# Attention heads in pairs on the two array halves, delta-rule keys left unnormalised, and new step orders

## The diff under test

Four things change.

1. `sA` and `sB` of the odd head now do both heads of a pair, alternating between partitions 0 to 63 and 64 to 127 and writing two banks; the even head's step only takes its bank. `oB` does two heads in one step, into the two partition halves of one bank. `prob`, `mx` and `pT` hold two heads; maxima and reciprocals are taken per pair.
2. Key blocks are no longer squared, summed and scaled. `G` and `kt` use the unnormalised keys. A new VectorE step `kd` reads the diagonal of `G` (a key's squared norm), ScalarE (`kn`) takes its log and its root. The log goes in as a bias of the decay's exponential (`lm`, now one call for each head), the root as a scale of `vtv`.
3. The buffers for two heads (`prob`, `pT`) are placed over others.
4. All four step lists are reordered; `stat`, the sum for the mixer's norm, moves from behind `part:0:1` to ahead of `part:0:0`, and the `rstd` step of ScalarE from behind five splits to the front.

```diff
 PE_WORK = work("""
-part:0:0 part:0:1 stat part:0:2 bkc part:0:3 part:1:0 part:1:1 part:1:2 part:1:3 tail part:3:0 ba
-part:3:1 part:3:2 part:3:3 part:4:0 sB:0 sA:0 part:4:1 part:4:2 part:4:3 part:5:0 dcol part:5:1 ss:4 part:5:2
-ss:5 part:5:3 part:6:0 part:6:1 ss:6 D:1 D:0 part:6:2 ss:7 part:6:3 part:7:0 part:7:1 btok:0 part:7:2 pT:0
...
+stat part:0:0 bkc sA:0 part:0:1 part:0:2 part:0:3 part:1:0 part:1:1 part:1:2 part:1:3 tail sB:0 part:3:0 ba part:3:1
+part:3:2 part:3:3 sA:1 part:4:0 sB:1 part:4:1 part:4:2 part:4:3 part:5:0 part:5:1 dcol part:5:2 part:5:3 D:1 part:6:0
+part:6:1 D:0 part:6:2 part:6:3 part:7:0 btok:0 pT:0 part:7:1 part:7:2 part:7:3 pT:1 D:2 G:2 part:8:0 G:1 btok:1 G:0
...
 ACT_WORK = work("""
-hi:1:0 hi:1:1 hi:2:0 rstd hi:3:0 hi:3:1 hi:4:0 bkv hi:4:1 hi:5:0 tap:2 hi:5:1 gx silu:2 hi:6:0 sq:2 tap:3 hi:6:1
...
+rstd hi:1:0 hi:1:1 bkv hi:2:0 hi:3:0 hi:3:1 hi:4:0 hi:4:1 gx hi:5:0 hi:5:1 tap:2 hi:6:0 hi:6:1 ex:0 tap:3 ex:1 hi:7:0
...
                     elif kind == "G":
-                        pe.wait_ge(*S("qk_normed", keys_normed))
+                        pe.wait_ge(*S("silu_done", keys_ready))
                         heads(step, L, L, k, k)
...
+                    elif kind in ("sA", "sB") and t % 2 == 0:
+                        continue
                     elif kind == "sA":
                         pe.wait_ge(*S("unit_out", max(RANK["out", UNIT_OF[x, 0]] for x in ("kb", "qb"))))
-                        pe.matmul(bank[:, 0:P], bq[r, b, 0:P], bk[r, b, 0:P], start=True, stop=True)
-                        fill(pe.matmul(bank[:, P:3 * P], bq[r, b, P:2 * P], bk[r, b, 0:2 * P], start=True, stop=True), step)
+                        banks = (small(("sA", t - 1)), bank)
+                        for i, r in enumerate(halves_of_rows):
+                            pe.matmul(banks[i][:, 0:P], bq[r, b, 0:P], bk[r, b, 0:P], start=True, stop=True)
+                        for i, r in enumerate(halves_of_rows):
+                            fill(pe.matmul(banks[i][:, P:3 * P], bq[r, b, P:2 * P], bk[r, b, 0:2 * P], start=True, stop=True),
+                                 ("sA", t - 1 + i))
...
                     elif kind == "oB":
-                        wait_drained(pe, ("pT", t))
+                        for i in range(2):
+                            wait_drained(pe, ("pT", 2 * t + i))
...
+                        for to, values, cols, first, last in spans:
+                            for i, r in enumerate(halves_of_rows):
+                                v = slice(64 * (2 * t + i), 64 * (2 * t + i) + 64)
+                                pe.matmul(bank[r, to], values[:, v], pT[i][:, cols], start=first, stop=last)
...
                     elif kind == "lm":
                         wait_drained(act, ("D", t))
-                        me.do(A(lm[0:L, :, 0:L], lm[0:L, :, 0:L], ACT.Exp), "lm_done")
+                        for h in range(H):
+                            me.do(A(lm[0:L, h, 0:L], lm[0:L, h, 0:L], ACT.Exp, bias=gt[0:L, KL, t, h:h + 1]),
+                                  "lm_done" if h == H - 1 else None)
+                    elif kind == "kn":
+                        act.wait_ge(*S("ss_done", 3))
+                        me.do(A(gt[:, KS], gt[:, KS], ACT.Ln, bias=C("eps")))
+                        me.do(A(gt[:, KN], gt[:, KS], ACT.Exp, scale=0.5))
+                        me.do(A(gt[:, KL], gt[:, KS], ACT.Copy, scale=-1.0), "kn_done")
...
+                    elif kind == "kd":
+                        wait_filled(dve, ("G", t))
+                        for h in range(H):
+                            me.do(V.scalar_tensor_tensor(U[0:L, h, 0:L], small(("G", t))[0:L, h * L:(h + 1) * L], 1.0,
+                                                         C("ident", L, L), ALU.mult, ALU.mult,
+                                                         accum_out=gt[0:L, KS, t, h:h + 1]),
+                                  "ss_done" if h == H - 1 else None)
```

More of the change, by code:

```diff
@@ L100 @@
[L100 to L104, removed]
@@ new lines @@
+part:6:1 D:0 part:6:2 part:6:3 part:7:0 btok:0 pT:0 part:7:1 part:7:2 part:7:3 pT:1 D:2 G:2 part:8:0 G:1 btok:1 G:0
+part:8:1 part:8:2 part:8:3 part:9:0 part:9:1 part:9:2 btok:2 part:9:3 ss:0 Y:2:2 oB:0 Y:0:2 Y:1:2 sB:2 Z:0:2 sB:3
+part:10:0 Z:2:2 ss:1 Z:1:2 sA:2 sA:3 part:10:1 Y:2:4 Y:0:4 kt:0 Y:1:4 part:10:2 Z:0:4 ss:2 ss:3 part:10:3 part:11:0
+part:11:1 Z:2:4 pT:2 Y:0:8 Z:1:4 part:11:2 pT:3 QK:2 Y:2:8 Y:1:8 Z:0:8 QK:0 part:11:3 Z:1:8 oB:1 part:12:0 QK:1 Y:0:16
+Z:2:8 Y:1:16 part:12:1 part:12:2 part:12:3 Z:0:16 Y:2:16 part:13:0 Y:0:32 Z:1:16 part:13:1 part:13:2 Z:0:32 Y:1:32
@@ L108 @@
+Z:2:16 part:13:3 Z:1:32 cqk:0 cqx:0 ctok:0 part:14:0 Y:2:32 Y:0:64 Y:1:64 cqk:1 oC:0 cqx:1 part:14:1 Z:1:64 R:0 Z:0:64
+vt:0 part:14:2 vt:2 ctok:1 vn:0 part:14:3 Su:0 oC:1 R:1 vt:1 o:0 kS:1 part:15:0 on:0 vn:1 ctok:2 cqk:2 part:15:1 lc
+part:15:2 cqx:2 part:15:3 Z:2:32 proj:0:0 o:1 oC:2 kS:2 on:1 cm:0 cm:1 proj:1:0 vn:2 cv:0 cv:1 o:2 proj:0:1 kt:1 kt:2
+on:2 R:2 proj:1:1 proj:0:2 proj:1:2 Su:1 proj:0:3 proj:1:3 proj:1:4 proj:0:4 proj:0:5 proj:0:6 proj:1:5 proj:1:6
+proj:0:7 Su:2 proj:1:7
 """)
@@ L115 @@
-y:1:64 oCv:0 silu:5 vtv:0 as:2 hi:15:1 vtv:2 vnv:0 oCv:1 hi:16:0 Suv:0 sh:0 vtv:1 osq:0 sh:1 rno:0 hi:16:1 lcv
-gs vnv:1 hi:17:0 hi:17:1 osq:1 zs oCv:2 z:2:32 rno:1 csq:0 csq:1 vnv:2 crn:0 crn:1 sh:2 osq:2 sh:3 rno:2 ktv:1
-sh:4 sh:5 sh:6 sh:7 ktv:2 hx
+rstd hi:1:0 hi:1:1 bkv hi:2:0 hi:3:0 hi:3:1 hi:4:0 hi:4:1 gx hi:5:0 hi:5:1 tap:2 hi:6:0 hi:6:1 ex:0 tap:3 ex:1 hi:7:0
+hi:7:1 hi:8:0 eD:1 hi:8:1 silu:2 silu:3 tap:0 btv:0 pTv:0 eD:2 pTv:1 silu:0 hi:9:0 btv:1 hi:9:1 kn lm:1 lm:2 lm:0 sq:0
+tap:1 tap:4 btv:2 hi:10:0 rn:0 hi:10:1 oBv:0 hi:11:0 silu:1 rn:1 hi:11:1 sq:1 ktv:0 ex:2 ex:3 hi:12:0 rn:2 rn:3 pTv:2
@@ L118 @@
+tap:5 pTv:3 hi:12:1 swap:0 hi:13:0 hi:13:1 oBv:1 swap:1 hi:14:0 hi:14:1 y:0:32 as:1 z:0:32 y:1:32 as:0 z:1:32 y:2:32
+y:0:64 ed silu:4 y:1:64 hi:15:0 oCv:0 silu:5 vtv:0 hi:15:1 vnv:0 vtv:2 Suv:0 hi:16:0 oCv:1 vtv:1 osq:0 rno:0 hi:16:1
+sh:0 vnv:1 as:2 sh:1 lcv gs hi:17:0 zs hi:17:1 osq:1 z:2:32 oCv:2 rno:1 csq:0 csq:1 vnv:2 crn:0 crn:1 osq:2 sh:2 sh:3
+rno:2 ktv:1 sh:4 sh:5 sh:6 hx ktv:2 sh:7
 """)
 DVE_WORK = work("""
-lo:1:0 lo:1:1 out:0 lo:2:0 lo:3:0 lo:3:1 out:1 out:2 lo:4:0 g1 lo:4:1 out:3 lo:5:0 conv:2:0 conv:2:1 sAv:0 sBv:0
@@ L121 @@
[L121 to L129, removed]
+lo:1:0 out:0 lo:1:1 lo:2:0 lo:3:0 out:1 out:2 lo:3:1 lo:4:0 g1 lo:4:1 out:3 sAv:0 lo:5:0 lo:5:1 g2 sAv:1 sBv:0
+conv:2:0 sBv:1 mx:0 out:4 conv:2:1 lo:6:0 conv:3:1 lo:6:1 pr:0 conv:3:0 lo:7:0 out:5 ndc lo:7:1 lmx:0 out:6 lo:8:0
@@ new lines @@
+lo:8:1 lmx:1 conv:0:0 conv:0:1 kd:2 lmx:2 kd:1 kd:0 lo:9:0 lo:9:1 out:7 U:1 W:1 out:8 U:0 U:2 conv:1:0 W:2 W:0 lo:10:0
+y:2:2 y:0:2 conv:1:1 z:0:2 y:1:2 sBv:2 sBv:3 z:2:2 lo:10:1 sAv:2 z:1:2 sAv:3 y:2:4 y:0:4 lo:11:0 nk:0 mx:1 y:1:4 out:9
+z:0:4 lo:11:1 nk:1 pr:1 lo:12:0 y:0:8 z:2:4 nk:2 nk:3 z:1:4 out:10 aT:2 y:2:8 conv:4:0 z:0:8 y:1:8 aT:0 z:1:8 rotv:0
+lo:12:1 lo:13:0 y:0:16 out:11 z:2:8 aT:1 y:1:16 conv:4:1 z:0:16 out:12 y:2:16 lo:13:1 z:1:16 lo:14:0 conv:5:0 rotv:1
+z:2:16 cqv:0 ctv:0 cqw:0 conv:5:1 lo:14:1 out:13 cqv:1 cqw:1 qd:1 z:0:64 z:1:64 Rv:0 qs:1 ctv:1 lo:15:0 qs:2 lo:15:1
@@ L130 @@
+Rv:1 kSv:1 lo:16:0 out:14 ctv:2 og:0 lo:16:1 out:15 cqv:2 qd:2 cqw:2 lo:17:0 lo:17:1 kSv:2 cmv:0 cmv:1 og:1 cg:0 gg:0
+cg:1 gg:1 zg:0 og:2 zg:1 zg:2 lx Suv:1 Rv:2 res:0 Suv:2
 """)
 POOL_WORK = work("""
-pad:2 pad:3 ug:1 pad:0 ug:0 last:3 pad:1 last:2 last:0 ug:2 pad:4 last:1 pad:5 last:4 sl:0 last:5 sl:1 sl:2 sl:3
-sl:4 sl:5 sl:6 sl:7 store:r2 store:g1 store:btok store:lc store:r1 store:g2
+pad:2 pad:3 ug:1 ug:0 pad:0 last:3 pad:1 last:2 ug:2 pad:4 last:0 last:1 pad:5 last:4 last:5 sl:0 sl:1 sl:2 sl:3 sl:4
@@ L134 @@
+sl:5 sl:6 sl:7 store:r2 store:g1 store:btok store:lc store:r1 store:g2
 """)
@@ L152 @@
             "eD", "lm", "y", "as", "ktv", "vtv", "vnv", "osq", "Suv", "rno", "btv", "oCv", "ug",
-            "lmx", "U", "W", "z", "aT", "qs", "kSv", "og", "zg", "ctv", "cqv", "cqw", "qd", "Rv")
+            "lmx", "kd", "U", "W", "z", "aT", "qs", "kSv", "og", "zg", "ctv", "cqv", "cqw", "qd", "Rv")
 def small_uses():
@@ L193 @@
                  product=22, act_hi_done=22, act_lo_done=22, x_ffn1=8, x_out=4, x_ffn2=8, hi_half=16, lo_half=16,
-                 unit_out=16, pads_zero=1, state_kept=6, tap0_done=6, conv_done=12, last_kept=6, silu_done=6, sq2_done=4,
-                 rn_done=8, qk_normed=8, gates_in=1, gates_act=1, gates_done=1, nd_done=1, ed_done=1, spread=3, eD_done=2,
-                 lm_done=3, tri_done=3, assembled=3, qs_done=2, gn_done=3, rno_used=3, z_done=1, gated=3, maxima=4, exps=4, probs=4,
+                 unit_out=16, pads_zero=1, state_kept=6, tap0_done=6, conv_done=12, last_kept=6, silu_done=6, sq2_done=2,
+                 rn_done=4, qk_normed=4, ss_done=3, kn_done=1, gates_in=1, gates_act=1, gates_done=1, nd_done=1, ed_done=1, spread=3, eD_done=2,
```

(136 more changed lines are left out.)

5 lines of the change are left out of this document (removed).

## The program it belongs to

```python
def l2norm(x):
    return x * lax.rsqrt(jnp.sum(x * x, axis=-1, keepdims=True) + EPS)
...
    x = x + 0.5 * swiglu(rmsnorm(x, norm_ffn1[l]), ...)
    m, st = token_mix(rmsnorm(x, norm_mix[l]), ...)      # w_in, three groups, w_out
    x = x + m
    x = x + 0.5 * swiglu(rmsnorm(x, norm_ffn2[l]), ...)
...
    qa = l2norm(qa.reshape(B_, L, H_A, DK_A)) * DK_A ** -0.5      # DeltaNet
    ka = l2norm(ka.reshape(B_, L, H_A, DK_A))
...
    # gdn_chunk: decay, k k^T, a triangular solve, state update
    a_low = jnp.where(strict, jnp.einsum('bhik,bhjk->bhij', kb, k) * lmask, 0.0)
    sol = lax.linalg.triangular_solve(m, rhs, left_side=True, lower=True, unit_diagonal=True)
...
    # band attention, per head: own chunk and up to 8 before (sample: cache and own)
    s = jnp.einsum('bqhd,bkhd->bhqk', q, kk) * DH_B ** -0.5 + rel_bias[...]
    p = jax.nn.softmax(s, axis=-1)
    o = jnp.einsum('bhqk,bkhd->bqhd', p, vv)
```

## Where the time went without the edit

| what | before |
| --- | --- |
| time, median of 3 | 1383.2 us (1383.18 to 1383.41) |
| profiled execution | 1382.63 us, span 1380.9 us |
| TensorE busy | 1364.8 us (99%) |
| VectorE busy | 816.1 us (59%) |
| ScalarE busy | 672.6 us (49%) |
| granted TensorE clock | 0.996 of full |
| 310 to 330, 330 to 350, 350 to 370, 370 to 390 us: VectorE busy | 17.35, 18.25, 17.29, 18.36 of 20 us |
| one decode score step `sB`, layer 0 | 0.48 us, from 337.33 to 337.81 |
| waits of TensorE, as the view of waits lists them | 3.2 + 1.4 at the start; 2.3 ahead of sums of squares; 1.0 for `aT` |

### One profiled run, no edit

How to read it: one execution, slowest core, us unless ns; L and a number is a source line. 1 busy time by engine, 2 the same in 40 slices (tenths; PEclk the granted TensorE clock), 3 DMA queues, 4 the chain that set the end, 5 groups by cost and what they waited for, 6 DMA issues and landing times.

```text
span 1380.9 us, 25678 instructions
## 1 busy us (share of the span) xinstructions
PE 1364.8 (99%) x10689; PEld 1326.1 (96%) x10689; DVE 816.1 (59%) x1018; ACT 672.6 (49%) x836; POOL 128.6 (9%) x186
## 2 busy tenths in 40 slices
PE   8999999999999999999999999999999999999997
PEld 7999999998999999999999999999989899999997
DVE  4555544578876655554555554446889565555432
ACT  6333334377677533333443334345867764333333
POOL 0200001040003200000120000011300041000010
PEclk9999999999999999999999999999999999999999
DMA  6744445532323544435565444554322344444442
GB/s 198 238 152 152 123 134 156 170 101 85 93 94 94 161 151 152 152 114 147 166 186 184 146 149 125 148 152 141 120 84 75 109 134 147 145 142 140 125 145 79
DMA packets 228012, 190.14 MB, mean 138 GB/s; under 512 B 6093, under 2 KB 225654, under 8 KB 227926
## 3 DMA queue, kind: packets, MB, share of 16 engines
q1 hardware_dynamic: 224992, 181.02, 42.3%
q0 software_dynamic: 2416, 7.55, 1.9%
q10 hardware_dynamic: 518, 0.38, 0.1%
HBM read 184.92 MB, written 5.59 MB: 138 GB/s over the span
## 4 chain that ended last, share of the span: by engine, by line
PE 94%; DVE 3%; ACT 1%; DMA 1%; issue 0%; SPq 0%; POOL 0%; DVEq 0%; ACTq 0%; POOLq 0%
PE psum L716 23%; PE psum L718 22%; PE psum L717 22%; PE psum L872 5%; PE psum L874 5%; PE psum L873 4%; PE psum L817 2%; PE psum L822 1%; PE psum L897 1%; PE psum L899 1%; PE psum L898 1%; DMA raw<-in_w_ffn_gate 1%; PE psum L927 1%; DVE Vn L1821 0%; PE psum L1020 0%; PE psum L972 0%
## 5 line engine op out<-in xcount | busy, mean ns | idle before, releaser
L1155 ACT ACTIVATE whi<-raw 128x2048 fp32r<-128x2048 f32 (+1 forms) x154 | 260.8, 1693 | 533.5 <-PE psum L718 526.7
L716 PE MATMUL psum<-hh,whi 128*128 128x320 f32 x1408 | 437.3, 311 | 3.6 <-DVE wlo L1565 3.2
L1565 DVE TENSOR_TENSOR wlo<-raw,whi 128x2048 fp32r<-128x2048 f32 (+1 forms) x154 | 310.8, 2018 | 218.1 <-ACT whi L1155 218.0
L717 PE MATMUL psum<-hl,whi 128*128 128x320 f32 x1408 | 436.2, 310 | 0.0
L718 PE MATMUL psum<-hh,wlo 128*128 128x320 f32 x1408 | 436.2, 310 | 0.0
L716 PEld LDWEIGHTS psum<-hh,whi 128*128 128x128 f32 x1408 | 265.4, 189 | 5.2 <-DVE wlo L1565 3.4
L717 PEld LDWEIGHTS psum<-hl,whi 128*128 128x128 f32 x1408 | 265.6, 189 | 0.1
L718 PEld LDWEIGHTS psum<-hh,wlo 128*128 128x128 f32 x1408 | 265.3, 188 | 0.0
L716 PE MATMUL psum<-act_hi,whi 128*128 128x320 f32 x704 | 217.9, 309 | 0.0
L717 PE MATMUL psum<-act_lo,whi 128*128 128x320 f32 x704 | 217.4, 309 | 0.0
L718 PE MATMUL psum<-act_hi,wlo 128*128 128x320 f32 x704 | 217.4, 309 | 0.0
(11 more groups left out here) (343 smaller groups left out, 1499.7 us busy)
## 6 DMA issues: line engine op xcount, KB each, us to landing
raw<-in_w_ffn_gate SPq DMA_DIRECT2D x44, 1024.0 KB, 5.2
raw<-in_w_ffn_up SPq DMA_DIRECT2D x44, 1024.0 KB, 5.2
raw<-in_w_ffn_down SPq DMA_DIRECT2D x64, 704.0 KB, 4.6
raw<-in_w_in SPq DMA_DIRECT2D x30, 1024.0 KB, 5.4
raw<-in_w_out SPq DMA_DIRECT2D x8, 1024.0 KB, 5.1
bias_copies<-bias_row POOLq DMA_DIRECT2D x2, 768.0 KB, 6.8
tok<-in_x_prompt SPq DMA_DIRECT2D x2, 512.0 KB
bias<-bias_copies POOLq DMA_DIRECT2D x2, 512.0 KB, 5.3
```

What stands on the lines that cost most here:

```text
L716: pe.matmul(out, wh, hi[:, k0 + k, :], start=start and k == 0, stop=False)
L717: pe.matmul(out, wh, lo[:, slot[k] if slot else k0 + k, :], start=False, stop=False)
L1155: ins = A(whi[:, slot_of(u), 0:n], raw[:, u % RAW, 0:n], ACT.Copy)
L1565: V.tensor_tensor(wlo[:, s, 0:n], raw[:, u % RAW, 0:n], whi[:, s, 0:n].bitcast(F32), ALU.subtract).then_inc(lo_done, 1)
```

## On the chip

Run time stayed within half a per cent, up by 0.39%.

The changed kernel takes 1388.65 us (median of 6, 1386.85 to 1390.26) against 1383.31 us (median of 6, 1382.99 to 1384.42): ratio 1.0039, 95% interval 1.0029 to 1.0050. It is slower by 5.3 us.

A forecast was written before the change was run, and what follows sets the result against it. TensorE, busy 1364.8 of 1380.9 us, was taken as the bound. Gains of about 9 us a layer, against 2.8 us of standstill and 1.5 of new waits, left about 5 a layer, 10 in all: 1373 us, range 1366 to 1381.

The forecast's parts named there:

- four sums of squares fewer: On TensorE, four of eight sums of squares leave each layer, at 0.65 us each: 2.6 us a layer gained.
- heads in pairs: Attention score and output steps on TensorE, 10 us a layer for four heads: pairing saves slightly less than half, 4.5 us.
- fewer switches between projection and small steps: On TensorE, switching less often between projection pieces and the mixer's small steps gives perhaps 1 us a layer.
- The stop at the norm's sum: Ahead of the input projection's first piece, TensorE should stand still for 2.8 us a layer, awaiting the norm's statistics.
- I allow 1.5 us a layer for new waits.: Middle of the mixer: VectorE takes on diagonal products and loses key scaling; 1.5 us a layer allowed for new waits.
- The way to a slower kernel: VectorE bounds mid-mixer: 7 us a layer more waits at pairs' softmax and triangular solves, about 1387 us; slower: chance 0.05.

## Afterwards

### Why the prediction was wrong

**The main cause.** The kernel became slower because TensorE, which had been busy 99% of the time, now stops for 2.8 us at the start of each mixer and for 3.1 us in its middle, and in the profiled execution runs at half clock behind three of these four stops. With two edits to the changed kernel, the norm's sum put back behind two pieces of the projection and one table load in place of three ahead of the first use of the key norms' logarithm, it took 1375.2 us: 13.4 us below the changed kernel's 1388.65, and 8.0 below the kernel before. The waits of TensorE in the two mixers fell with it from 13.7 to 6.2 us.

**The bound was read rightly, the gain put too high.** TensorE's own small steps set the time where nothing stops it. Forecast: about 8 us a layer (2.6 from four sums of squares fewer, 4.5 from heads in pairs, 1 from fewer switches between projection and small steps). Measured, in a mixer with full clock and its waits taken off: 5.6 us. The pairs gave what they were to give, slightly more: two heads' scores take 0.85 us, two heads' outputs 1.18 and two heads' decode scores 0.48, where one head took 0.85, 1.17 and 0.48, which is 5.0 us a layer. The sums of squares were put too high, 0.65 us each from one that followed a wait; one between two projection pieces of the kernel before costs 0.54 (291.26 to 291.95, less the 0.15 of a matmul's own slot), 2.2 us a layer. That would be 7.2. Where the other 1.5 us went is open; the gain from fewer switches can't be seen by itself.

**The stop at the norm's sum was forecast to the tenth.** The sum now stands ahead of the projection but needs GpSimd's last addition: 2.8 us a layer from GpSimd's row of the kernel before, 2.80 measured in both layers. That it may also cost clock was left out. With the sum alone put back the kernel took 1379.4 us, 9.2 less, of which the stops are 5.6.

**The step that failed: "I allow 1.5 us a layer for new waits."** The other new waits came to about 4 us a layer (4.2 and 3.9). The new steps were weighed by what they add to VectorE's busy time, which hardly changed (816.1 to 813.0 us). Their place in the chain is what counted. Before, the keys' norms were done ahead of `G`, the product of the keys, and the decay's exponential `lm` was ready in time, so every `U`, the matrix for the solve, was done within 4 us of the end of its `G`. Now the norms come out of `G` itself: diagonal, logarithm, `lm` with the logarithm as bias, `U`. The last `G` of a layer's three tiles ended about 320.4 us in the first mixer, and the `U` whose bank TensorE waited for ended at 334.4, 14 us later; TensorE had six pieces of projection, about 10.6 us, to put in between.

ScalarE held most of the chain: three table loads (3.84 us) and twelve calls of `lm` (4.93 us) where there had been three calls. With two of the loads out the wait for `U` fell from 3.1 to 0.6 us a layer and the kernel took 1382.3 us, 6.4 less. That is not all saved waiting: the solve behind `U` then waited more, all waits in the mixers fell by 2.0 us, and most of the rest is clock (a mean of 0.995 in the middle of the runs against 0.992, an estimated 4 us). VectorE's order held the last 3.0 us: the exponentials of that tile were done at 330.96, and its `U` started at 333.97 behind other steps. Whether another order of VectorE would have done as much with all three loads in place was not run. Nor was the pairing run without the unnormalised keys, or the twelve calls of `lm` changed by themselves.

The Trainium skill, "ScalarE: Activation LUTs", section "Table sets: the hidden batching unit", says that a logarithm followed by an exponential needs one load, since one set holds both. The trace of the changed kernel shows two loads, of 1.28 us each, for this pair, and a third when the kernel asks for the joint set; with the joint set asked for first, one.

**What was put at nothing: the clock behind a stop.** The granted clock falls to half (1.2 of 2.4 GHz) behind the stops at 331 to 334 us, 929 to 932 and 1008 to 1011. Stretches of 4 us there were granted 0.57 (from 334 us), 0.63 (932), 0.75 (1008), 0.50 (1012) and 0.89 (1016) of full clock. They lose at most 1.7, 1.5, 1.0, 2.0 and 0.4 us, some 6 us in all, as part of the 1.0 falls into the stop itself. So in the profiled execution: 10.4 us more of waits in the two mixers, some 6 of clock, some 11 of work saved, which comes to 5, and the two mixers are 4.5 us longer (201.9 and 204.3 us against 200.9 and 200.8). Against the forecast of 10 us less, each of three terms is some 5 us off: the waits beyond those allowed, the smaller gain, and the clock.

The clock does not fall behind every stop. In the first mixer's opening stop, as long as the second's, it stayed at 1.00, and with the two table loads out it stayed full in both mixers though both opening stops were there. That is the likely cause of the wider spread of the changed kernel's runs (3.4 us against 1.4): its slowest execution had a mean granted clock of 0.989, its fastest 0.993.

The Trainium skill, "TensorE: Matmul & The Clock Gate", section "What's actually happening", describes such a gate between two levels, released by activity. The rows agree in the levels: a matmul of 320 columns starts every 0.27 us behind the stop at 929 us and every 0.15 us later on.

**The other side.** The way to a slower kernel was named as VectorE becoming the bound, with 7 us of waits a layer beyond those allowed and a time of 1387 us. The measured 1388.65 lies close to it by chance: the waits beyond those allowed were about 2.6 us a layer, they did not stand at each softmax and each solve, and VectorE was idle for 3.8 us in the middle of the chain. Its load was not the limit, but the order of its steps counted: with one step moved, so that the waited-for bank came free early, the kernel took 1393.2 us. The stop went from the bank to the first step of the solve, 3.95 us, and the clock was low behind all four stops.

### What to carry to other kernels

When a step is taken off the busiest engine by computing its result later, from the output of another step, price the new chain from that output to its first user, call by call, with table loads and with the steps that stand in between on each engine's list, and count what the busy engine has to do meanwhile; the change in busy time says nothing of it. On an engine that is busy 99% of the time a stop of 3 us can cost more than 3 us: here the clock was low behind three of four such stops, and not behind the fourth. Before moving a reduction ahead of the work that hid it, look up when its last input arrives.

### What was not expected of the hardware

- An engine granted full clock lost it behind stops of 2.8 to 4 us, but not behind each: of two equal stops of 2.80 us in one execution, one was followed by 1.00 and one by 0.63 in the next 4 us. Behind the first of them another execution, of the kernel with one VectorE step moved, had 0.50.
- Two fp32 matmuls on the two halves of the array, with 64 rows or 64 columns each, took about as long as one: 0.85 and 1.18 us for the steps of two heads, 0.85 and 1.17 for one.
- A logarithm and an exponential of twelve columns, 0.30 and 0.21 us of work, cost 3.84 us of table loads, the one that brings back the joint set behind them included.
